# A conv-taps share and the weight split moved between engines in a four-layer trunk

**Profile.** How to read it: one execution, slowest core, us unless ns; L and a number is a source line. 1 busy time by engine, 2 the same in 40 slices (tenths; PEclk the granted TensorE clock), 3 DMA queues, 4 the chain that set the end, 5 groups by cost and what they waited for, 6 DMA issues and landing times.

```text
span 2597.9 us, 34084 instructions
## 1 busy us (share of the span) xinstructions
PE 2574.2 (99%) x14649; PEld 2235.0 (86%) x14649; DVE 1421.1 (55%) x1639; ACT 1049.3 (40%) x1692; POOL 1.4 (0%) x10
## 2 busy tenths in 40 slices
PE   9999999999999999999999999999999999999999
PEld 7999888889888898888898898888898999888888
DVE  7978333277454663333784473333677977333276
ACT  6765222226233252222362253222356765222235
POOL 0000000000000000000000000000000000000000
PEclk9999999999999999999999999999999999999999
DMA  5203333324222223333232323333322113333322
GB/s 161 66 26 98 97 97 97 99 88 130 89 98 89 82 90 97 97 98 106 82 98 97 98 74 110 95 97 104 97 90 97 60 36 94 98 96 97 99 84 79
DMA packets 193290, 239.63 MB, mean 92 GB/s; under 512 B 14908, under 2 KB 139124, under 8 KB 193012
## 3 DMA queue, kind: packets, MB, share of 16 engines
q1 hardware_dynamic: 192564, 236.94, 28.8%
q10 hardware_dynamic: 576, 0.52, 0.1%
HBM read 233.21 MB, written 2.10 MB: 91 GB/s over the span
## 4 chain that ended last, share of the span: by engine, by line
PE 91%; DVE 7%; ACT 1%; issue 0%; DMA 0%; SPq 0%; DVEq 0%
PE psum L782 16%; PE psum L781 16%; PE psum L783 16%; PE psum L926 13%; PE psum L799 6%; PE psum L801 6%; PE psum L800 6%; PE psum L840 3%; PE psum L771 2%; PE psum L772 2%; PE psum L777 2%; DVE w_lo L1587 1%; DVE xf L1817 1%; DVE xf L1837 1%; DVE rstd L1829 1%; PE psum L1103 1%
## 5 line engine op out<-in xcount | busy, mean ns | idle before, releaser
L1587 DVE TENSOR_TENSOR w_lo<-raw,w_hi 128x1024 fp32r<-128x1024 f32 x431 | 517.9, 1222 | 566.2 <-ACT w_hi L1175 565.2
L1175 ACT CAST w_hi<-raw 128x1024 fp32r<-128x1024 f32 x431 | 445.1, 1048 | 673.2 <-DMA raw<-in_ffn_w_up_dram 331.8
L781 PE MATMUL psum<-a_hi,w_lo 128*128 128x512 f32 x928 | 361.4, 389 | 0.0
L783 PE MATMUL psum<-a_hi,w_hi 128*128 128x512 f32 x928 | 361.2, 389 | 0.0
L782 PE MATMUL psum<-a_lo,w_hi 128*128 128x512 f32 x896 | 348.8, 389 | 0.0
L781 PE MATMUL psum<-h_hi,w_lo 128*128 128x512 f32 x872 | 341.6, 392 | 0.0
L783 PE MATMUL psum<-h_hi,w_hi 128*128 128x512 f32 x872 | 339.6, 389 | 0.0
L782 PE MATMUL psum<-h_lo,w_hi 128*128 128x512 f32 x856 | 333.4, 389 | 0.0
L926 PE MATMUL psum<-a_hi,w_lo 128*128 128x256 f32 x1088 | 280.1, 286 | 6.7 <-DVE w_lo L1587 5.1
L926 PE MATMUL psum<-a_hi,w_hi 128*128 128x256 f32 x1088 | 276.6, 283 | 0.0
L926 PEld LDWEIGHTS psum<-a_hi,w_lo 128*128 128x128 f32 x1088 | 208.7, 192 | 8.7 <-DVE w_lo L1587 4.6
(11 more groups left out here) (299 smaller groups left out, 4053.9 us busy)
## 6 DMA issues: line engine op xcount, KB each, us to landing
raw<-in_ffn_w_gate_dram SPq DMA_DIRECT2D x176, 256.0 KB, 2.8
raw<-in_ffn_w_up_dram SPq DMA_DIRECT2D x176, 256.0 KB, 3.1
raw<-in_ffn_w_down_dram SPq DMA_DIRECT2D x176, 256.0 KB, 2.8
raw<-in_a_w_pw_dram SPq DMA_DIRECT2D x94, 256.0 KB, 2.9
raw<-in_ple_w_gate_dram SPq DMA_DIRECT2D x64, 256.0 KB, 2.7
raw<-in_b_w_in_dram SPq DMA_DIRECT2D x64, 256.0 KB, 2.9
raw<-in_c_w_in_dram SPq DMA_DIRECT2D x48, 256.0 KB, 2.9
raw<-in_b_w_out_dram SPq DMA_DIRECT2D x32, 256.0 KB, 2.7
```

The lines of the kernel that those rows point to most:

```text
L781: pe.matmul(bank(grp.g, j), st_lo, mv_hi, start=(k == 0), stop=False, skip_group_check=by_tiles(grp))
L783: done = pe.matmul(bank(grp.g, j), st_hi, mv_hi, start=False, stop=(ku == last and a == UK - 1), skip_group_check=by_tiles(grp))
L1175: act.copy(hi_u[u % RING], raw_u[u % RING]).then_inc(hi_ready, 1)
L1587: dve.tensor_tensor(lo_u[u % RING], raw_u[u % RING], hi_u[u % RING].bitcast(F32), ALU.subtract)\
```

**Timings so far.**

| | before |
|---|---|
| time, median of three runs | 2602.82 us |
| profiled execution, its span | 2597.9 us |
| TensorE matmul busy (share) | 2574.2 us (99%) |
| VectorE busy | 1421.1 us (55%) |
| ScalarE busy | 1049.3 us (40%) |
| GpSimd busy | 1.4 us (0%) |
| `w_lo` on VectorE (L1587) | x431, 517.9 us |
| `w_hi` on ScalarE (L1175) | x431, 445.1 us |
| DMA, mean rate over the span | 92 GB/s |
| TensorE's granted clock, all slices | 9 tenths or more |
| windows 100 to 160 us, VectorE busy | 55.28 of 60.00 us |

**Computes.**

```python
def causal_depthwise_conv(x, w):
    k, c = w.shape
    return lax.conv_general_dilated(
        x, w[:, None, :].astype(x.dtype), window_strides=(1,), padding=[(k - 1, 0)],
        dimension_numbers=("NWC", "WIO", "NWC"), feature_group_count=c)

def mixer_conformer_conv(x, w_pw1, b_pw1, w_dw, b_dw, ln_g, ln_b, w_pw2):
    h = x @ w_pw1 + b_pw1                       # 1024 -> 2048
    a, g = jnp.split(h, 2, axis=-1)
    h = a * jax.nn.sigmoid(g)
    h = causal_depthwise_conv(h, w_dw) + b_dw   # 31 taps, 1024 channels
    h = jax.nn.silu(layer_norm(h, ln_g, ln_b))
    return h @ w_pw2                            # 1024 -> 1024
```

**Patch.** In both convolution layers, for the weight units of the input projection (from the seventh unit of the program on) and of the output projection, GpSimd loads the weights straight into `w_hi`, ScalarE writes their negated rounding into `w_lo`, and GpSimd issues a second transfer of the same weights that adds onto `w_lo`. VectorE no longer splits these 18 + 24 units. VectorE makes all 31 taps of tile 3, in pairs with tile 2; TensorE keeps tiles 4, 5 and 6 and the 27 taps of tile 7. The blocks that VectorE made and its addition of TensorE's share are gone. Tile 6 now has the place in the block and split buffers that tile 3 and tile 6 had.

```diff
-DIAGS_TO_CENTRE = 4
-DIAGS_TO_EVICT = 5
+PARTS_TO_EVICT = 4
 TAPS_LAST = 9
 CENTRE_AT = 24
-K_SHARED = 6
-SHARED = 2
-PHASED = ((4, 0), (5, 0), (3, K_SHARED), (6, 0))
+PHASED = (4, 5, 6)
+ADD_LAG = 2
 TILE_ROWS = P // 2
 DIAGS_A_UNIT = 6
 SGU_BLOCK = 128
...
-            return lo_ready, u + 1
+            if u in summed:
+                return lo_landed[u % RING], sum_landings(u)
+            return lo_ready, lo_counts[u]
 
...
 
+        summed_runs = [[u for grp in s.groups + following(s).groups for u in range(grp.unit, grp.unit + grp.units) if u >= RING]
+                       for s in stages if s.kind == "conv_in"]
+        summed = set().union(*summed_runs)
+        lo_counts = [sum(v not in summed for v in range(u + 1)) for u in range(totals["unit"])]
+
+        def raw_landings(u):
+
+            return 32 * sum(v not in summed for v in range(u % RING, u + 1, RING))
+
+        def sum_landings(u):
+
+            return 16 * sum(n_parts(v) for v in range(u % RING, u + 1, RING) if v in summed)
+
         def slot_freed(u):
...
+                        for i, c in enumerate(starts)]
+            if grp.unit + k0 // UK in summed:
+                return [((whole, whole), view[:, rows, starts[0]:starts[0] + BANK])]
+            return [((whole, i), view[:, k0 + i, starts[0]:starts[0] + BANK]) for i in range(UK)]
...
 
-            def parts_of(s, grp, k0):
...
+                        if u not in summed:
+                            load(u, parts_of(s, grp, ku * UK))
                         if grp.unit + ku == RING - 1:
...
+            def load_hi(u):
+
+                s, grp, ku = unit_place(u)
+                pool.wait_ge(*slot_freed(u))
+                dst = hi_u[u % RING].rearrange("p (a n) -> p a n", a=UK)
+                for to, view in parts_of(s, grp, ku * UK):
+                    pool.dma_start(dst[to], view).then_inc(hi_landed[u % RING], 16)
+
+            def add_raw(u):
+
+                s, grp, ku = unit_place(u)
+                pool.wait_ge(hi_ready, u + 1)
+                dst = lo_u[u % RING].rearrange("p (a n) -> p a n", a=UK)
+                for to, view in parts_of(s, grp, ku * UK):
+                    pool.dma_start(dst[to], view, accum_op=ALU.add).then_inc(lo_landed[u % RING], 16)
+
+            for run in summed_runs:
+                added = run[0]
+                for u in run:
+                    s, grp, ku = unit_place(u)
+                    held = s.kind == "mixer_out" and grp.index == 1 and ku == AHEAD
+                    while added < (u if held else u - ADD_LAG + 1):
+                        add_raw(added)
+                        added += 1
+                    load_hi(u)
+                while added <= run[-1]:
+                    add_raw(added)
+                    added += 1
 
 
...
 
-                c, n_diags, n_diag = s.layer // 3, 2 * (len(PHASED) - 1) + len(LAST_PARTS), 0
+                c, n_diags, n_diag = s.layer // 3, 2 * len(PHASED) + len(LAST_PARTS), 0
                 pe.wait_ge(pe_done, s.groups[-1].end())
                 take_half(s.taps_g)
-                for n, (m, k0) in enumerate(PHASED):
+                for n in range(len(PHASED)):
                     pe.wait_ge(conv_lo_ready, len(SPLIT_TILES) * c + n + 1)
                     if n >= 2:
                         pe.wait_ge(phase_out, len(PHASED) * c + n - 1)
-                    if n == SHARED:
-                        pe.wait_ge(no_blocks, c + 1)
-                        pe.wait_ge(shared_blocks, 2 * (c + 1))
-                    else:
-                        n_diag += 1
-                        pe.wait_ge(diag_ready, n_diags * c + n_diag)
-                    for e in range(k0, TAPS_A + 1):
-                        if n != SHARED and e == phase_part(n):
+                    n_diag += 1
+                    pe.wait_ge(diag_ready, n_diags * c + n_diag)
+                    for e in range(TAPS_A + 1):
+                        if e == PHASE_PART:
                             n_diag += 1
                             pe.wait_ge(diag_ready, n_diags * c + n_diag)
...
 
-                act.wait_ge(raw_landed[u % RING], 32 * (u // RING + 1))
-                act.copy(hi_u[u % RING], raw_u[u % RING]).then_inc(hi_ready, 1)
+                r = u % RING
+                if u in summed:
+                    act.wait_ge(hi_landed[r], sum_landings(u))
+                    act.activation(lo_u[r], hi_u[r].bitcast(F32), ACT.Copy, scale=-1.0).then_inc(hi_ready, 1)
+                    return
+                act.wait_ge(raw_landed[r], raw_landings(u))
+                act.copy(hi_u[r], raw_u[r]).then_inc(hi_ready, 1)
 
...
                             for z in range(2):
                                 no_block(t, z * (TAPS_A + 1) * TILE_ROWS)
-                            last = no_block(t, SHARED_AT + (TAPS_A - K_SHARED + 1) * TILE_ROWS)
-                        last.then_inc(no_blocks, 1)
-                        more_blocks(s, 3, 0, phase_part(3))
+                        more_blocks(s, 2, 0, PHASE_PART)
                         act.wait_ge(prod_ready, s.prod0 + 4)
+                        conv_hi(s, 2)
                         conv_hi(s, 3)
-                        conv_hi(s, 4)
                         conv_begin(s, DT - 1, TAPS_PE)
                         split_more(AHEAD)
                         phase_evict(s, 0)
-                        more_blocks(s, 3, phase_part(3), TAPS_A)
-                        phase_evict(s, 1)
+                        more_blocks(s, 2, PHASE_PART, TAPS_A)
                         phase_place(s, 0)
                         last_diags(s, 0)
+                        phase_evict(s, 1)
+                        last_diags(s, 1)
                         phase_place(s, 1)
+                        save_centre(s)
+                        for part in range(2, PARTS_TO_EVICT):
+                            last_diags(s, part)
                         phase_evict(s, 2)
-                        for part in range(1, DIAGS_TO_CENTRE):
-                            last_diags(s, part)
-                        save_centre(s)
-                        for part in range(DIAGS_TO_CENTRE, DIAGS_TO_EVICT):
-                            last_diags(s, part)
-                        phase_evict(s, 3)
-                        for part in range(DIAGS_TO_EVICT, len(LAST_PARTS)):
+                        for part in range(PARTS_TO_EVICT, len(LAST_PARTS)):
                             last_diags(s, part)
                         conv_squares(s)
                         conv_norm(s)
...
                                 act.wait_ge(prod_ready, s.prod0 + 3)
-                                for i in range(3):
+                                for i in range(2):
                                     conv_hi(s, i)
                                 conv_begin(s, 2, 0)
...
-                    weight_lo(u)
+                    if u not in summed:
+                        weight_lo(u)
                 lo_end[0] = max(end, lo_end[0])
...
-                own.settle()
-                y = by_phase(tiles(h_f32, CONV_Y + PHASED[n][0]))
-                own.add(dve.tensor_tensor(y, y, phased(turned(n)[1]), ALU.add))
-
-            def make_shared_blocks(s, part):
-
-                dve.wait_ge(pe_done, s.groups[-1].end())
-                m, n = PHASED[SHARED][0], TAPS_A - K_SHARED
-                taps = (taps_lo if part else prm_taps(s)).rearrange("p (k m) -> p k m", m=DT)[:, K_SHARED:TAPS_A, m:m + 1]
-                to = (h_hi, h_lo)[part][:, SHARED_AT + TILE_ROWS:SHARED_AT + (n + 1) * TILE_ROWS]
-                dve.tensor_tensor(three(to, n), many(rep, n), taps.broadcast_to([P, n, TILE_ROWS]), ALU.mult)\
-                   .then_inc(shared_blocks, 1)
-
             def place_centred(s, n):
...
                 own.add(dve.tensor_tensor(both, both, y(4, 2), ALU.add))
-                place_centred(s, 3)
+                place_centred(s, 2)
                 own.settle()
...
 
-            def convolve_alone(s, m, first, end):
-
-                sums = tiles(h_f32, CONV_Y + m), tiles(tmp, 5)
-                for k in range(first, end):
-                    own.settle(back=1)
-                    tap_alone(s, m, k, sums[(k - first) % 2], fresh=(k == first + 1))
-                own.settle()
-                own.add(dve.tensor_tensor(sums[0], sums[0], sums[1], ALU.add))
-
             def gated_input(s, grp):
 
                 gate = tiles(tmp, 2 * (grp.g % 2), 2)
...
                         conv_lo(s, 2)
-                        for part in range(2):
-                            make_shared_blocks(s, part)
-                        convolve(s, 2, *w, 4, K_SHARED, TAPS_A, "a_b_dw", fresh=False, lo_end_at=ahead)
                         conv_lo(s, 3)
-                        conv_lo(s, 4)
+                        convolve(s, 2, *w, 4, TAPS_A, TAPS_A, "a_b_dw", fresh=False, lo_end_at=ahead)
                         lo_to(ahead)
                         lo_more(AHEAD)
-                        convolve_alone(s, 2, K_SHARED, TAPS_A)
```

(61 more changed lines are left out.)

**Forecast.** TensorE was taken as busy nearly throughout, but made to wait for VectorE's late sum of tiles 0 to 3. 2602.8 + 16 (later sum, two layers) + 3 (second transfer) gave about 2622 us, range 2608 to 2642.

**Outcome.** Run time went up by 1.5%.

The changed kernel takes 2639.82 us (median; 2636.68 to 2643.55), the kernel before in the same runs 2602.68 us. The ratio is 1.0146, with a 95% interval of 1.0131 to 1.016: 37 us slower. The profiled execution after has a span of 2637.3 us, 39.4 us more than before.

The account below looks back on a forecast made before the run.

Parts of the forecast that it names:

- 16 us for the taps: Both convolution layers: norm and output projection start about 8 us later per layer behind VectorE's late sum, 16 us for two layers.
- 3 us for the transfer: Output projections of two layers: the second transfer lengthens a weight unit's way, estimated at 1 to 2 us a layer.
- TensorE then reaches the centre matmul at 131.5 us: Convolution layer: without tile 3's taps and edge block, TensorE arrives at 131.5 us instead of 141.16.
- the 528 of the prediction: Convolution layer: 88 x 6 = 528 matmuls taken to run on TensorE between 99.85 us and the centre matmul.
- VectorE's sum, forecast near 148 us: Sum of tiles 0 to 3: after tile 6's cast, splits and 36 us of taps, ends about 8 us later than 139.9.
- The prediction's contrary case: VectorE does not wait for tile 6's cast, removed splits count fully, sum ready near 132 us: about 2586 us.
- The weight splits taken off VectorE lie largely before this point, where it then only waits earlier.: VectorE before the cast of tile 6: removing weight splits there mostly just makes it wait earlier; no size given.
- the norm and the output projection start about 8 us later: From sum to first eviction at 154.52 the path is VectorE's, so its 8 us delay passes on: 16 us for two layers.
- with two units of lag the input projection should hide it: Input projection: two units of lag should hide the second transfer's longer way for a weight unit.
- the prediction's other case: A queue on GpSimd that can't feed the ring would give more than 2640 us.
- 1 to 2 us a layer: Output projection: only two slots are ahead, so the second transfer adds 1 to 2 us a layer, an estimate.

**Why the prediction was right in its direction and short by half.**

The prediction gave 2622 us with a range of 2608 to 2642 and 0.87 for slower; measured were 2639.82 us. The time is inside the range, by 2 us, but the forecast loss was 19 us and the measured one 37. That the range holds it is owed to its width and not to the sum, whose two terms, 16 us for the taps and 3 us for the transfer, were both too small.

**The main cause of the outcome.** In each convolution layer TensorE needs VectorE's sum of the first four channel tiles for one matmul (the centre matmul, with which it makes their mean). It waits for this sum, 36.8 us in the two layers, because VectorE has to put 54 tap instructions of 0.66 us (35.8 us) between the last input group and the sum. With only the taps moved and the weights split as before, the kernel took 2626.56 us against 2600.78, 26 us more. With 26 of the 54 instructions left out of the changed kernel (17 us a layer) it took 2605.05 us against 2600.78, a loss of 4 us instead of 37. The second cause is the transfer that adds the weights onto their negated rounding: with it alone the kernel took 2617.32 us, 16.5 us more. The two don't quite add up (42 for 37 measured). Part of this is that the removed weight splits bring the sum of layer 0 2.8 us earlier; the rest was not traced.

**The step "TensorE then reaches the centre matmul at 131.5 us" was nearly met and buys nothing.** Its last matmul before the wait ended at 133.2 us, 8.0 us earlier than the centre matmul came before, as its taps began at 101.1 instead of 99.85. (The row of 690 matmuls less the 156 of tile 3 gives 534, not the 528 of the prediction, a slip of 0.4 us.) It then stood idle until 149.50. What it saved is spent in a longer wait.

**VectorE's sum, forecast near 148 us.** It ended at 149.35 in layer 0, behind the same chain that was forecast: the cast of tile 6, two splits, 35.8 us of taps, 1.9 us of sum. This step held; of the 1.4 us that it was short 1.0 is the cast, which began at 109.44 instead of 108.48. The prediction's contrary case, that VectorE would not wait for the cast and the kernel would take 2586 us, did not arise: it idled 4.5 us. (The terms of that case, two times 9.3 us off 2602.8, give 2584.) Even with ScalarE's casts put first the sum still came 5.4 us later than before.

**"The weight splits taken off VectorE lie largely before this point, where it then only waits earlier."** This held: with all of them back the sum of layer 0 came just 2.8 us later. A relief ahead of a gate is lost at the gate.

**The step "the norm and the output projection start about 8 us later" was too small: 11.1 us in layer 0.** The sum was 9.4 us late instead of 8. The rest is what the wait leaves behind. TensorE's granted clock fell to 0.50 (1.2 GHz) during 16 us of waiting and stayed there some 6 us into the work after it, so that tile 6 was finished another 2.4 us later, and VectorE then idled 2.0 us for its transfer. The prediction had taken this path as VectorE's alone, at the pace of the trace before, in which the clock is never down in this stretch. The Trainium skill, "TensorE: Matmul & The Clock Gate", section "What's actually happening", has the throttled state as the default that activity releases. The trace agrees: 1.00 before the wait, 0.50 in it and after it, 1.00 again from 156 us.

**The step "with two units of lag the input projection should hide it" failed in layer 3.** There the sum was 16.1 us late against 9.4 in layer 0, with all 16 units on the GpSimd queue. The queue's share of the 16 DMA engines was 103.4% between 1,990 and 2,060 us. The input projection's transfers of 256 KB landed some 6 us after their issue, where SyncE's took 2.9 before, and the one of 512 KB that the chain passes took 7.9. ScalarE, which waits for the weights in order, made its casts late, and VectorE took in the last input group 8.2 us later than before (the shift of layer 0 taken off). With the taps as before and a second transfer that overwrites, which fills 75.6% of the engines there, layer 3's sum was not late (-0.2 us, against +2.0 with the adding one). So the lag, which covers latency, did not cover a queue this full, and it was VectorE's long run of taps that had no slack to take the delay: with the taps as before it cost 2 us or less. TensorE itself waited only 1.5 us for weights of an input projection: the prediction's other case, a queue that can't feed the ring and more than 2640 us, did not arise in that form, and the full queue cost time only by way of ScalarE and VectorE. With the taps alone moved, layer 3's sum was 11.7 us late, much as layer 0's 12.2.

**The term "1 to 2 us a layer" for the output projection measured 5.6 and 5.8 us.** The last two units can only be loaded when two slots come free. They then pass a load (4.0 us), a rounding (1.1 us) and an adding transfer (7.1 us) in series, where the kernel before had 3.1, 1.1 and a split of 1.2 us. TensorE waits 4.1 us in layer 0 and 3.5 us in layer 3, and over the next 3 us has a granted clock of 0.66 and 0.70. With the taps as before and just these four units handled as before, the kernel with the adding transfer took 2603.78 us against 2602.09, no difference beyond the interval. With a second transfer that overwrites instead of adding, it took 2607.36 us against 2602.09: 11 of 16.5 us are the adding itself. The prediction had no row for such a transfer, and its 1 to 2 us were an estimate from none; this is the term that it had most wrong in proportion. The Trainium skill, "DMA: Bandwidth & Descriptors", section "Anatomy of one DMA — SWDGE (gpsimd) path", gives 2.0 us and bytes over 436 GB/s for a transfer issued by GpSimd, by estimate 3.2 us for 512 KB. The plain load of 3.9 to 4.0 us is not far from it; the adding one, 7.1 us, is more than twice it, and there the measurement decides.

The 4.4 us between layer 3's 16.1 us and the 11.7 of the taps alone are the transfer's net effect, late weights less the removed splits; these two were not told apart. The half clock after the wait comes behind the sum and is no part of either. Whether the wait could be hidden by placing the centre matmul later in TensorE's order was not tried.

**What to carry to other kernels.**

Before work is moved from one engine to another, find the next place where the receiving engine's result is waited for, and count what then stands between its last input and that place; relief given to it ahead of that input is lost there. A transfer in two legs costs most where the ring has the fewest slots ahead: exempting four of 42 units here took back 15 of 16.5 us. And a wait on TensorE can cost more than its length: here waits of 16.3, 4.2 and 2.4 us were each followed by some 3 to 6 us at half the clock.

**What the runs showed of the hardware that was not expected.**

- An adding transfer is slow both to land and in what it takes of the engines: 7.9 us for 512 KB beside 4.9 us for an overwriting one at the same place, and nearly the same traffic fills 101.5% of the 16 engines with adding (13.61 MB in 70 us) and 79.5% without (14.15 MB), both with the taps as before. The kernel before moved 6.60 MB with 28.6%. Per MB that is 4.3% from SyncE's queue, 5.6% from GpSimd's, both without adding, and 7.5% when half the bytes add. What makes the difference between the first two was not tested.
- GpSimd itself is busy 0.73 us with issuing a plain transfer of 512 KB in the output projection (1.2 us for some in the input projection of layer 3) and 1.2 us with an adding one, 135 us in the whole kernel.
- A wait of 4.2 us, in the kernel with the adding transfer alone, was followed by a granted clock of 0.52 over 3 us. A wait of 2.4 us in layer 3, in the changed kernel with 26 tap instructions a layer fewer, was followed by 0.51 over 3.2 us. After one of 1.8 us in layer 0, in the kernel whose second transfer overwrites, it stayed at 1.00.
